# Gathered V rows: two groups of eight behind their U rows instead of one

## The edit

The number of groups by which V follows U becomes a constant, and it is 2. A layer's program on GpSimd then begins with sixteen gathers of U, goes on with U and V in turn, the V row sixteen picks behind, and ends with sixteen gathers of V. Buffers and waits are the same.

```diff
 BUFS = 8
+BEHIND = 2
...
-                for g in range(NG + 1):
+                for g in range(NG + BEHIND):
                     for n in range(g * GRP, (g + 1) * GRP):
                         if g < NG:
                             if n % SLOTS == 0:
...
                             if L * PICKS + n >= BUFS:
                                 pool.wait_ge(S("u_dotted"), L * PICKS + n - BUFS + 1)
                             gather(peer_u, n, u_rows, "u_loaded")
-                        if g > 0:
-                            if L * PICKS + n - GRP >= BUFS:
-                                pool.wait_ge(S("v_used"), L * PICKS + n - GRP - BUFS + 1)
-                            gather(peer_v, n - GRP, v_rows, "v_loaded")
+                        if g >= BEHIND:
+                            v = n - BEHIND * GRP
+                            if L * PICKS + v >= BUFS:
+                                pool.wait_ge(S("v_used"), L * PICKS + v - BUFS + 1)
+                            gather(peer_v, v, v_rows, "v_loaded")
```

## The computation

```python
best_s, best_pos = lax.top_k(cand_s, PEER_TOPK)
idx = jnp.take_along_axis(cand_i, best_pos, axis=-1)
gate = jax.nn.softmax(best_s, axis=-1)
u = expert_u[idx]
act = jax.nn.gelu(jnp.einsum('thkd,td->thk', u, x_blk), approximate=False)
vsel = expert_v[idx]
return jnp.einsum('thk,thkd->td', (gate * act).astype(vsel.dtype), vsel)
```

## Baseline

| | before |
|---|---|
| median of 3 runs | 1927.8 us (1922.27 to 1932.6) |
| the profiled execution: own time, span | 1926.9 us, 1924.8 us |
| V gathers on GpSimd (L277) | x512, busy 530.8 us, mean 1037 ns |
| U gathers on GpSimd (L277, two groups) | x512, busy 256.3 and 262.2 us |
| TensorE products with V (L515) | busy 1013.0 us |
| VectorE dot products (L1104, two groups) | busy 313.6 us each |
| the chain that ended last | POOL 28%, DMA 28%, PE 22%, issue 10%, DVE 9% |

### Its profile

One profiled execution on the slowest core, in us unless ns is written; L12 is line 12 of the kernel. 1 busy time (PEld: TensorE's weight loads), 2 busy tenths in 40 slices (PEclk: granted clock), 3 DMA queues, 4 the chain that ended last, 5 costly groups with the idle time before them and its releaser, 6 DMA issues.

```text
span 1924.8 us, 13990 instructions
## 1 busy us (share of the span) xinstructions
PE 1384.3 (72%) x4217; PEld 671.6 (35%) x4217; DVE 1089.2 (57%) x2438; ACT 424.7 (22%) x1083; POOL 1073.0 (56%) x1060
## 2 busy tenths in 40 slices
PE   7979227657777777777798783177677777777776
PEld 6759202212222222222386683022222222222222
DVE  5655887764454454444466657867744544544443
ACT  5555101111121111111265652011111111111111
POOL 2000057787777777777300000477877777777774
PEclk9999659999999999999997797599899999999999
DMA  9150169999999999999930410499999999999997
GB/s 331 55 196 1 44 216 375 378 335 407 409 409 409 409 410 409 409 409 409 380 129 1 140 58 1 161 382 375 325 400 409 408 409 409 406 406 409 409 408 299
DMA packets 165873, 594.16 MB, mean 309 GB/s; under 512 B 17317, under 2 KB 17353, under 8 KB 165801
## 3 DMA queue, kind: packets, MB, share of 16 engines
q0 software_dynamic: 157136, 574.88, 76.7%
q1 hardware_dynamic: 8288, 18.35, 2.6%
q10 hardware_dynamic: 376, 0.05, 0.0%
HBM read 592.17 MB, written 1.05 MB: 308 GB/s over the span
## 4 chain that ended last, share of the span: by engine, by line
POOL 28%; DMA 28%; PE 22%; issue 10%; DVE 9%; ACT 1%; DVEq 0%; ACTq 0%
DMA arena<-in_peer_v_dram,hnT 28%; POOL arena L277 21%; PE banks L346 8%; POOL raw L277 7%; PE banks L515 6%; PE banks L340 6%; DVE arena L1136 2%; DVE arena L1134 1%; DVE arena L1138 1%; DVE split L864 1%; DVE arena L1179 0%; DVE arena L1183 0%; DVE arena L1187 0%; PE banks L449 0%; PE banks L496 0%
## 5 line engine op out<-in xcount | busy, mean ns | idle before, releaser
L515 PE MATMUL banks<-arena,hnT 128*128 128x512 f32 x2048 | 1013.0, 619 | 479.8 <-DMA arena<-in_peer_v_dram,hnT 275.5
L515 PEld LDWEIGHTS banks<-arena,hnT 128*128 128x128 f32 x2048 | 353.7, 192 | 1137.8 <-issue 823.7
L277 POOL DMA_INDIRECT arena<-in_peer_v_dram,hnT x512 | 530.8, 1037 | 163.9 <-issue 91.3
L1104 DVE CUSTOM_DVE_ANT_0 raw<-raw,hrows 128x1024 f32<-128x1024 f32 x256 | 313.6, 1225 | 309.0 <-DMA raw<-in_peer_u_dram,hnT 308.8
L1104 DVE CUSTOM_DVE_ANT_0 arena<-arena,hrows 128x1024 f32<-128x1024 f32 x256 | 313.6, 1225 | 309.1 <-DMA arena<-in_peer_u_dram,hnT 309.1
L277 POOL DMA_INDIRECT raw<-in_peer_u_dram,hnT x256 | 256.3, 1001 | 350.2 <-DVE hnT L1192 272.8
L277 POOL DMA_INDIRECT arena<-in_peer_u_dram,hnT x256 | 262.2, 1024 | 78.1 <-issue 78.1
L777 ACT ACTIVATE hnT<-hnT 128x8 f32<-128x8 f32 x64 | 13.4, 209 | 1069.0 <-DVE hnT L1104 1069.0
L785 ACT ACTIVATE hnT<-ident,hnT 128x128 f32<-128x128 f32 x512 | 156.6, 388 | 149.5 <-DVE hnT L1112 146.2
L864 DVE TENSOR_TENSOR split<-arena,split 128x512 fp32r<-128x512 f32 x192 | 127.2, 690 | 94.1 <-ACT split L603 93.5
L346 PE MATMUL banks<-split,hnT_split 128*128 128x512 f32 x672 | 155.7, 392 | 3.5 <-DVE split L864 2.6
(11 more groups left out here) (170 smaller groups left out, 552.3 us busy)
## 6 DMA issues: line engine op xcount, KB each, us to landing
arena<-in_peer_w_query_dram POOLq DMA_DIRECT2D x8, 2048.0 KB, 16.6
arena<-in_diff_w_in_dram SPq DMA_DIRECT2D x6, 2048.0 KB, 14.3
arena<-in_gla_w_in_dram POOLq DMA_DIRECT2D x5, 2048.0 KB, 22.9
arena<-in_peer_v_dram,hnT POOLq DMA_INDIRECT x512, 6.6
arena<-in_gla_w_out_dram POOLq DMA_DIRECT2D x2, 2048.0 KB, 10.7
raw<-in_peer_u_dram,hnT POOLq DMA_INDIRECT x256, 6.6
arena<-in_peer_u_dram,hnT POOLq DMA_INDIRECT x256, 6.6
arena<-in_diff_w_out_dram POOLq DMA_DIRECT2D x2, 2048.0 KB, 11.0
```

Source lines behind the costliest of these rows:

```text
L277: pool.indirect_dma_start(rows(L * PICKS + n), None, table.rearrange("l e d -> (l e) d"), bass.IndirectOffsetOnAxis(ap=places[:, n:n + 1]. ...
L515: last = nc.tensor.matmul(bank(2 * (n // SLOTS) + half), diags[:, n % BUFS * P:(n % BUFS + 1) * P], v_rows(N)[:, half * 512:(half + 1) * 512],
L1104: V.tensor_tensor_reduce(out=u_rows(N), in0=u_rows(N), in1=hrows[:, n // SLOTS, :], scale=1.0, scalar=0.0, op0=ALU.mult, op1=ALU.add, accu ...
```

## Forecast, written ahead of the run

The GpSimd gather stream was taken to set the pace, TensorE the layer's end. Tail 13.9 less head 10.5 gives 3.4 us a layer, 6.9 us for two: 1934.5 us forecast, between 1921 and 1944 us.

## Measured

Run time went up by 0.87%.

| | before | after |
|---|---|---|
| median, 14 runs each | 1925.6 us (1917.5 to 1934.9) | 1944.4 us (1930.8 to 1953.2) |
| ratio, 95% interval | | 1.0087 (1.0064 to 1.011) |
| the profiled execution: own time, span | 1926.9, 1924.8 us | 1955.4, 1953.2 us |

The change makes the kernel 0.87% slower, 16.8 us by the ratio (12 to 21 us).

The account below looks back on a forecast made before the run.

Parts of the forecast that it names:

- the lag itself frees nothing: In the U and V gather stretches: V waits only for buffers and weights there in time, so longer lag frees nothing.
- the sum: Over a layer's two ends: 13.9 - 10.5 = 3.4 us slower a layer, 6.9 us for two, with nothing after to hide it.
- the tail costs 13.9 us a layer, paced by TensorE: Layer's end: 17 rows at 1.74 us after 8.1 us, 37.7 us in place of 23.8 us, 13.9 us more.
- the head, sixteen U gathers ahead of the first V in place of eight, gives back 10.5 us a layer: Layer's start: seven lone U steps take 12.0 us in place of 21.8 us, so U ends some 10.5 us earlier.
- The rival, a better rhythm beside the search (1917 us): Beside the search: about 65 pairs per layer lose half their 0.27 us excess, 18 us in all; faster by over 0.5%: 0.13.

## Looking back

### Why the prediction was right and where it missed

The main cause of the measured 0.87%: eight V rows per layer moved from the stream, where U and V overlap at 2.56 us a pair, behind the last U row, where TensorE works them off alone at 1.74 us a row (four products). The end of a layer, from the start of the last dot product to the last product, became 13.7 us longer in layer 1 and 15.0 us in layer 0, and the last dot product came only 5 to 6 us sooner to pay for it where no slow stretch fell into the stream. With the longer tail alone the kernel was 0.55% slower (interval 0.22 to 0.87%); with the longer lag in the middle of the layer alone, and both ends as before, it was unchanged (0.12%, interval -0.21 to 0.45%).

- *That the lag itself frees nothing*: right as far as the runs test it, which is behind the search: there the lag held over 18 of 32 groups moved the time by less than can be measured. What paces that stream was only half seen: GpSimd issues without a pause there, as forecast, but it follows the DMA, which has nothing to spare at 409 GB/s (last section). No term of the sum changes by it.
- *That the tail costs 13.9 us a layer, paced by TensorE*: right. 17 rows at 1.73 us ended 37.5 us after the last U gather in layer 1, against 37.7 us forecast. Layer 0 cost 1.1 us more than forecast. With half of TensorE's work on the last eight V rows left out, layer 1 ended 6.7 us sooner.
- *That the head, sixteen U gathers ahead of the first V in place of eight, gives back 10.5 us a layer*: this is the term that was mis-sized, and it made the forecast 6.9 us where 16.8 us were measured. Its own two workings gave 9.8 us (21.8 - 12.0) and 10.2 us (8 x 1.28), and 10.5 stands above both; the seven lone steps took 13.2 us where 12.0 were reckoned. At the seventeenth U gather the gain was there: 27.5 us in place of 37.4 and 37.6 us, 10 us. At the seventy-third, about where the search ends, 4.4 and 5.8 us of it were left. Single executions differ by more than that: with V one group behind up to there, the way to the seventy-third took 192.8 to 201.5 us in the six layers of three traces (mean 197.8 us), with V two groups behind 187.5 to 193.4 us in six layers (mean 191.4 us). So 6.4 us were left on average, and all of the gain in one layer only. With 6.4 us and the measured tail (14.4 us, the mean of 13.7 and 15.0) the sum is 8.0 us a layer, 16 us for two, inside the measured 12 to 21 us.
- *Where the rest of the gain went*: up to the seventy-third U gather GpSimd issued 128 gathers where it had issued 136, but about as many of them began while a dot product ran (66 and 70, before 67 and 69), and more of these had over 0.3 us of it still to go (46 and 38, before 37 and 34); such a gather stands still until the dot product is over. The time beyond 0.94 us a gather summed to 34.1 and 32.7 us, before to 28.5 us in both layers. Eight gathers fewer save 8 x 1.24 = 9.9 us (0.94 us each and a gap of 0.30 us), and 4 to 5.5 us more standing takes half of it. Over six layers each it is 32.1 us on average (28.2 to 34.1) against 28.5 us (23.5 to 32.2); as these overlap, its size is uncertain. Behind the search, the run with the lag in the middle shows eight U gathers without V between them in 10.3 us in layer 1 with nothing given back behind them. That the search's slices between the dot products set up this rhythm is read from the order of the instructions; no run changed the slices.
- *The rival, a better rhythm beside the search (1917 us)*: did not come; the window beside the search has 99 gathers in 140 us before and after.
- *The chances and the range*: within 0.5% was forecast as likeliest, at 0.57; 0.87% slower came, which had 0.30. The median of 1944.4 us stands at the very edge of the range of 1921 to 1944 us, which reached it by its width: the sum had 6.9 of the 16.8 us. (1927.8 + 6.9 is 1934.7, not 1934.5 us.)

Two things are open. With the longer head alone, paid for in the stream, the kernel was 0.81% slower (interval 0.45 to 1.16%). The sum gives 3.8 us a layer for it (10.2 us for eight V rows in the stream less 6.4 us), 0.4% for two layers, just under that interval. The execution that was traced, at 1929.8 us, is among the fastest of its twelve, so it does not show where the rest lies, and this run does not price the head. Nor is it tested whether the change makes slow stretches more frequent; the sum reaches the measured time without them.

### What to carry to other kernels

A longer lag between two streams of loads moves work from the overlapped middle to the two ends; it gains only where the second stream waited for the first one's results, so look first for that wait, and here there was none. Price an end by the engine that works alone there, and do not book as a gain what an earlier start of the first stream gives until the stretch behind it has shown that it keeps it.

### What the runs showed of the hardware

A gather that starts within a dot product waits for its end. Timeline of after in the slow stretch of layer 1, GpSimd and VectorE:

```profile
1474.94 1.23 DVE L1106 CUSTOM_DVE_ANT_0 raw<-raw,hrows 128x1024 f32<-128x1024 f32 x1 [2.00 <-DMA raw<-in_peer_u_dram,hnT]
1475.29 1.69 POOL L278 DMA_INDIRECT arena<-in_peer_v_dram,hnT  x1 [0.30 <-issue]
...
1477.28 0.94 POOL L278 DMA_INDIRECT raw<-in_peer_u_dram,hnT  x1 [0.31 <-issue]
1477.50 1.23 DVE L1106 CUSTOM_DVE_ANT_0 raw<-raw,hrows 128x1024 f32<-128x1024 f32 x1 [1.00 <-DMA raw<-in_peer_u_dram,hnT]
```

The first dot product ends at 1476.17, 0.88 us after the gather began, and the gather takes 1.69 = 0.88 + 0.81 us. The second gather began before its dot product and takes 0.94 us. The same sum holds for all 485 gathers of after that began over 0.15 us before the end of a dot product: the rest of it and 0.81 to 0.83 us. The Trainium skill, "SBUF — State Buffer", section "Who interferes with whom", says that a VectorE instruction with two inputs in SBUF contends with a GpSimd instruction that reads SBUF. The Trainium skill, "SBUF — State Buffer", section "Summary: rules for kernel authors", says that the second one to issue then blocks until the first finishes. The trace agrees: the dot product reads two tiles, the gather reads its row numbers from `hnT`, and it stands until the dot product's end.

The number of inputs shows in the search too, whose operations have the same length. Timeline of before beside layer 0's search, GpSimd and VectorE:

```profile
394.07 2.29 DVE L1183 TENSOR_TENSOR arena<-arena 128x2048 f32<-128x2048 f32 x1
394.13 3.04 POOL L277 DMA_INDIRECT arena<-in_peer_v_dram,hnT  x1 [0.30 <-issue]
...
397.42 2.28 DVE L1187 TENSOR_REDUCE arena<-arena 128x128 f32<-128x2048 f32 x1
397.47 0.93 POOL L277 DMA_INDIRECT arena<-in_peer_u_dram,hnT  x1 [0.30 <-issue]
```

The gather within the product of two tiles takes 3.04 = 2.23 + 0.81 us; the one within the sum over one tile takes 0.93 us.

Two rhythms follow from it. In the fast one half of the gathers begin inside a dot product, but only 0.2 us before its end; a group of eight pairs takes 20.5 us and the DMA moves 409 GB/s. When a quarter of them begin with more than 0.3 us to go (9 of 36 between 1460 and 1510 us in after, 1 of 39 in before), a group takes 22 to 23 us and the DMA moves 374 GB/s. The slow one also held after the search in layer 1 of the run with the longer tail alone (four groups in a row of 21.3 to 22.2 us, long before that program leaves the order of before), so it comes without the change too. It may be part of why the executions of one kernel spread over more than 1% (before: 1917.5 to 1934.9 us in 14 runs, 1913.5 to 1941.5 us in 35); that was not tested.

In the fast rhythm the DMA has nothing to spare. In layer 0 of before, two 2 MB transfers of the next layer's weights are issued among the gathers at 412 us; from then on a U gather lands 15.6 us after it began, in layer 1 after 6.6 us. The U gathers of before from 470 to 880 us and from 1430 to 1850 us (last line of their view):

```profile
DMA to landing us min/median/max: 15.4/15.6/16.1
```

```profile
DMA to landing us min/median/max: 6.5/6.6/7.4
```

Both stretches run at 20.5 us a group and 408 to 409 GB/s. The 9 us of backlog are not worked off in over 400 us, although two gathers could be issued in 2 x 1.24 = 2.48 us. In the run with the lag in the middle the lone U group of layer 0, slower by itself at 17.1 us for eight gathers, brought the landing from 15.5 to 7.9 us, and there it stayed. So the DMA sets the 2.56 us a pair; it reaches GpSimd through the dot products, which wait for a landing and hold up one gather of each pair. This is read from the traces; no run changed the bytes.
